# Rotating the keys of an attention block straight from PSUM, with VectorE forming the cosine product

## The diff under test

ScalarE no longer copies banks 3 and 4 to `straight`; it copies the 256 context columns only, and `k_copied` counts one step a head. VectorE's shuffle reads the two banks directly, and so does a new VectorE product with the cosines, which writes `straight`. GpSimd's `key_cos` is gone. The first transposes of a head wait for the new product (`k_cos`).

```diff
@@ transposes @@
                 pe.wait_ge(diff_done, 2 * g + 2)
-                pe.wait_ge(k_copied, min(2 * (g + 2), 2 * HEADS))
+                pe.wait_ge(k_cos, min(g + 2, HEADS))
@@ queries @@
-            pe.wait_ge(k_copied, 2 * h + 2)
+            pe.wait_ge(k_copied, h + 1)
@@ key_copy (ScalarE) @@
-            nc.scalar.activation(straight[:].rearrange("p (b n) -> p b n", b=2), ps[:, 3:5, :],
-                                 ACT.Copy).then_inc(k_copied, 1)
             nc.scalar.activation(turned[:, L:LT], ps[:, 5, 0:LC], ACT.Copy).then_inc(k_copied, 1)
@@ key_high (ScalarE) @@
-            act.wait_ge(k_copied, 2 * h + 2)
+            act.wait_ge(k_copied, h + 1)
@@ GpSimd @@
-        def key_cos(h):
-            pool.wait_ge(k_swapped, h + 1)
-            if h == 0:
-                pool.wait_ge(rope_in, 32)
-            nc.gpsimd.tensor_mul(straight[:], straight[:], rope[:, 0, :]).then_inc(k_cos, 1)
...
-        key_cos(0)
         split_low(("k", 1))
...
-            key_cos(h)
             if h < HEADS - 1:
                 split_low(("k", h + 1))
@@ key_rope (VectorE) @@
-            dve.wait_ge(k_copied, 2 * h + 2)
-            nc.vector.stream_shuffle(turned[:, 0:L], straight[:], MASK_HALF_SWAP).then_inc(k_swapped, 1)
+            raw = ps[:, 3:5, :].rearrange("p b n -> p (b n)")
+            dve.wait_ge(k_ready, h + 1)
+            if h > 0:
+                dve.wait_ge(k_hi_done, 2 * h)
+            nc.vector.stream_shuffle(turned[:, 0:L], raw, MASK_HALF_SWAP).then_inc(k_swapped, 1)
             if h == 0:
                 dve.wait_ge(rope_in, 32)
+            nc.vector.tensor_mul(straight[:], raw, rope[:, 0, :]).then_inc(k_cos, 1)
             dve.wait_ge(k_swapped, h + 1)
             nc.vector.tensor_mul(turned[:, 0:L], turned[:, 0:L], rope[:, 1, :]).then_inc(k_sin, 1)
```

## The program it belongs to

```python
k  = apply_rope((h @ w_k).reshape(B, L, ATT_HEADS, 2, ATT_DK), cos, sin)   # 1024 tokens: rotated
kc = (hc @ w_k).reshape(B, Lc, ATT_HEADS, 2, ATT_DK)                       # 256 context rows: not rotated

def apply_rope(x, cos, sin):
    return x * cos + rotate_half_axial(x) * sin

s = jnp.einsum('bhmqd,bhmkd->bhmqk', qb, k_all).astype(jnp.float32) * (ATT_DK ** -0.5)
p = jax.nn.softmax(s, axis=-1)
a = (p[:, :, 0] - lam * p[:, :, 1]).astype(v_all.dtype)
return jnp.einsum('bhqk,bhkd->bhqd', a, v_all)
```

## Where the time went without the edit

| what | value |
|---|---|
| time, median of 3 runs (lowest to highest) | 534.87 us (534.8 to 536.13) |
| span of the profiled execution, slowest core | 527.6 us |
| spans of all 8 cores | 521.4 to 527.6 us |
| busy over the span: TensorE / VectorE / ScalarE / GpSimd | 88% / 66% / 47% / 32% |
| TensorE busy, 185 to 225 us (keys of head 3) | 40.00 of 40 us, granted clock 1.00 |
| TensorE busy, 120 to 150 us (keys of head 1) | 24.34 of 30 us, granted clock 0.83 |
| start of the key shuffle for head 2 / 3 / 4 | 163.62 / 203.17 / 243.06 us |
| start of the first transposes for head 3 / 4 | 206.12 / 245.95 us |
| GpSimd's cosine product (L706) at 121.52 us | 3.39 us |
| GpSimd's subtraction for the next key weights (L700) at 124.87 us | 2.42 us |
| ScalarE's copy of the token columns (L535) at 116.66 us | 1.01 us |
| VectorE's 158-column query product (L834) at 91.29 us, GpSimd idle | 0.32 us |

### Its profile

How to read it: one execution, slowest core, us unless ns; L and a number is a source line. 1 busy time by engine, 2 the same in 40 slices (tenths; PEclk the granted TensorE clock), 3 DMA queues, 4 the chain that set the end, 5 groups by cost and what they waited for, 6 DMA issues and landing times. The chain is left out here.

```text
span 527.6 us, 7911 instructions; the slowest of 8 cores (521.4 to 527.6 us)
## 1 busy us (share of the span) xinstructions
PE 465.0 (88%) x3140; PEld 428.5 (81%) x3140; DVE 345.9 (66%) x452; ACT 250.4 (47%) x450; POOL 171.4 (32%) x116
## 2 busy tenths in 40 slices
PE   2398979996999999999999999999978979999293
PEld 2397879785889789979989979989858969999292
DVE  0365547569688777797777787756533453969934
ACT  2566553334523723733723733724623146758522
POOL 1667453024045015055015055013013035754113
PEclk9998989997899999999999999999987999999688
DMA  6999791144174030366030354021078355997001
GB/s 204 313 258 305 215 295 41 41 132 156 71 200 160 0 137 26 121 179 180 1 131 30 121 171 148 1 81 41 2 259 277 111 208 151 270 241 218 0 2 40
DMA packets 21205, 73.09 MB, mean 139 GB/s; under 512 B 2736, under 2 KB 4144, under 8 KB 21040
## 3 DMA queue, kind: packets, MB, share of 16 engines
q1 hardware_dynamic: 21168, 72.58, 45.1%
HBM read 72.05 MB, written 0.52 MB: 138 GB/s over the span
## 5 line engine op out<-in xcount | busy, mean ns | idle before, releaser
L305 PE MATMUL keep_ps<-at_wv_hi,at_h_hi 128*128 128x256 f32 x320 | 92.0, 288 | 1.1 <-ACT at_v L557 1.1
L305 PE MATMUL keep_ps<-at_wv_lo,at_h_hi 128*128 128x256 f32 x320 | 90.8, 284 | 0.0
L305 PE MATMUL keep_ps<-at_wv_hi,at_h_lo 128*128 128x256 f32 x320 | 90.8, 284 | 0.0
L584 ACT ACTIVATE at_prob<-keep_ps,at_peak 79x1280 f32<-79x1280 f32 x32 | 42.5, 1327 | 88.9 <-DVE at_peak L786 49.0
L711 POOL TENSOR_SCALAR at_prob<-at_prob,at_weight 79x1280 f32<-79x1280 f32 x16 | 21.4, 1336 | 172.9 <-DVE at_weight L795 172.6
L786 DVE TENSOR_REDUCE at_peak<-keep_ps 79x1 f32<-79x1280 f32 x32 | 47.5, 1486 | 45.3 <-PE keep_ps L335 45.3
L305 PEld LDWEIGHTS keep_ps<-at_wv_hi,at_h_hi 128*128 128x128 f32 x320 | 61.3, 191 | 2.0 <-ACT at_v L557 1.3
L305 PEld LDWEIGHTS keep_ps<-at_wv_hi,at_h_lo 128*128 128x128 f32 x320 | 62.3, 195 | 0.0
L305 PEld LDWEIGHTS keep_ps<-at_wv_lo,at_h_hi 128*128 128x128 f32 x320 | 61.3, 191 | 0.0
L296 PE MATMUL keep_ps<-at_h_hi,at_wk_hi 128*128 128x512 f32 (+1 forms) x192 | 50.6, 373 | 4.5 <-DVE at_h_lo L774 4.5
L1102 PE MATMUL keep_ps<-cf_h,cf_unit 128*128 128x158 f32 (+1 forms) x384 | 50.8, 296 | 3.7 <-ACT cf_h L1263 3.7
(11 more groups left out here) (183 smaller groups left out, 904.8 us busy)
## 6 DMA issues: line engine op xcount, KB each, us to landing
cf_unit<-in_w_f SPq DMA_DIRECT2D x40, 512.0 KB, 5.7
at_unit<-in_mod_t SPq DMA_DIRECT2D x32, 512.0 KB, 5.1
at_unit<-in_w_f SPq DMA_DIRECT2D x16, 512.0 KB, 3.6
st_xs<-in_x_t SPq DMA_DIRECT2D x8, 640.0 KB, 8.0
at_unit<-in_w_scale SPq DMA_DIRECT2D x8, 512.0 KB, 7.5
at_unit<-in_w_shift SPq DMA_DIRECT2D x8, 512.0 KB, 5.9
at_kv_raw<-in_w_k SPq DMA_DIRECT2D x8, 512.0 KB, 5.6
at_kv_raw<-in_w_v SPq DMA_DIRECT2D x8, 512.0 KB, 5.0
```

The lines of the kernel that those rows point to most:

```text
L305: last = nc.tensor.matmul(out, h[:, kt, tok], w[:, kt // 4, cols], start=(kt == 0 and part == 0), stop=(kt == KT - 1 and part == 2))
L584: nc.scalar.activation(prob[0:QROWS, buf, :], ps[0:QROWS, 0:3, :].rearrange("p b n -> p (b n)")[:, 0:LT], ACT.Exp, bias=peak[0:QROWS, s:s ...
```

## On the chip

The edit cost 0.82% of the run time.

The changed kernel is slower: 541.88 us median of 7 runs against 536.13 us for the kernel before, timed beside it; the ratio is 1.0082, 95% interval 1.0056 to 1.0109. Executions in which the cores of one die ran at a lower clock and took longer (three of the seven here) are left out of the ratio and of the times from here on: that leaves 540.4 us for the changed kernel, 4.2 us more than the kernel before.

What follows compares the result with a forecast made beforehand. TensorE was taken to bound the attention stage, busy without a gap from the keys of head 3 on. The terms -1.1 - 2.2 + 1.3 + 0.5 gave -1.5 us, near 533.2 us, between 530.5 and 536.3.

Steps and rivals of the forecast that it cites:

- Head 0 gains 1.1 us: Head 0's key chain loses the copy and the wait for GpSimd, so TensorE's 1.1 us wait goes: minus 1.1 us.
- Head 1 gains 2.2 us: Keys of head 1: about 0.5 us gained if the clock falls again, about 4 if spared; taken as minus 2.2 us.
- 2.5 us of new idling at the transposes: Head 1: transposes may start near 122.8 against 120.25, after shuffle and new product; about 2.5 us of new idle time.
- a shorter query chain: Head 1: query products no longer sit behind GpSimd, so the copy that ended 3.88 us of idling comes about 2.3 us earlier.
- a gain of 0.5 us only: Head 1, case where the granted clock falls again after the idling: the stage gains about 0.5 us.
- Head 2 loses 1.3 us: Head 2: 1.4 us lie between shuffle and transposes, 2.7 are needed: plus 1.3 us.
- Later heads lose 0.1 us each, 0.5 us in all: Heads after 2: 2.9 us there, which GpSimd's subtraction beside VectorE's difference may eat: plus 0.1 each, 0.5 in all.
- The way to slower that the forecast named: GpSimd's subtraction stretches difference and shuffle by 0.5 us in every head, and head 1's clock falls: about 536.5 us.

## Afterwards

### Why the prediction was wrong

The main cause: in the changed kernel GpSimd's subtraction for the next key weights starts just before VectorE's softmax difference (119.44 and 119.51 us), and VectorE stands still until it ends. The difference takes 3.6 to 3.7 instead of 1.55 us in six heads, the shuffle and the cosine product follow it, and TensorE's transposes, which may not overwrite the key banks before that product, wait 12.3 us in all. That this is the cause is shown: with one wait that lets the subtraction start after the difference, and all else of the change left as it is, the kernel took 521.2 us against 532.7 us of the changed kernel and 528.7 us of the kernel before, on one chip. The forecast was 1.5 us faster (from 534.87 us that is 533.4, not the 533.2 written, which decides nothing).

The prediction's steps, one by one:

- Head 0 gains 1.1 us, since the value copy on ScalarE comes sooner: the wait of 1.1 us is gone from the list. The start of head 0's softmax came about 2 to 3 us earlier (medians of 97.7 us before, 95.6 and 94.5 us after), but it moves by several us from core to core, so the size isn't settled.
- Head 1 gains 2.2 us, made of 2.5 us of new idling at the transposes and of a shorter query chain: the interval shrank by 3.2 us (41.6 to 38.4). The parts were other than forecast. The new idling was 4.35 us, not 2.5, for the stretched difference; and the clock did fall after it (0.83 and 0.60 in two stretches of 3 us), to which the forecast gave a gain of 0.5 us only. But before, 3.88 and 1.78 us of idling stood there, with the clock at 0.50 from 127 to 136 us; after, it was back at 1.00 by 130 us. So the number came near with parts that were off either way.
- Head 2 loses 1.3 us: the medians say 1.3 to 1.6 (40.2 to 41.6 and 41.9), but that is luck. The reason given, that 1.4 us lie between shuffle and transposes where 2.7 are needed, was read on one core, the slowest, where VectorE had waited 2.40 us for a late transfer of weights in that head:

```profile
156.21 1.22 DVE L769 SCALAR_TENSOR_TENSOR at_straight<-at_unit,at_row_c 128x1024 f32<-128x1024 f32 x1 [2.40 <-DMA at_unit<-in_mod_t]
```

On the three cores of the kernel before that show no such wait 3.1 us lie there. With the subtraction moved away the transposes of head 2 start without a wait on seven of eight cores (0.55 us on the eighth), and the interval is 39.8 us. What head 2 lost in the changed kernel has the same cause as the loss of the later heads.
- Later heads lose 0.1 us each, 0.5 us in all, since their transposes leave 2.9 us for shuffle and product: this is the step that failed. Heads 3 to 6 lost 1.3 to 1.6 us each, 5.6 to 6.0 us in all; only head 7, for which GpSimd has nothing left to subtract, lost nothing. The slack was as forecast, and the forecast named the right pair of operations, "GpSimd's weight subtraction, now beside VectorE's difference". It sized the meeting at some tenths of a us, where it is the rest of the GpSimd operation and adds 2.1 us to the difference. With the subtraction moved away, head 3's cosine product ends at 199.13 us and the transposes start at 199.79 us without a wait, so 0.66 us of the slack are to spare; 2.1 us more leave a wait of about 1.4 us, and 1.43 us were measured. The way to slower that the forecast named, with 0.5 us a head, had the same fault.

Where the size could have been read: in the kernel before, the query product that takes 0.32 us without GpSimd took 2.46 us and ended at 127.47 us, when GpSimd's subtraction (from 124.87 us, 2.42 us long) had just ended. That row was used for what the change would free, and not for what it would bring about elsewhere. The Trainium skill, page "SBUF — State Buffer", section "SBUF: two separate sides", states it as a lock: of a VectorE operation with two SBUF inputs and a GpSimd operation that reads SBUF, the one that starts first has the shared ports for its whole instruction, and the other fully blocks. The traces agree both ways round: VectorE blocked for 2.1 us when GpSimd was 0.07 us ahead, and GpSimd stretched from 2.4 to 3.42 us, with the difference undisturbed at 1.55 us, where ScalarE's copy was still there and the subtraction came 0.36 us after the difference.

With that term alone put right, the forecast's own sum reads -1.1 - 2.2 + 1.3 + 5.6 = +3.6 us; measured were 532.7 - 528.7 = +4.0 us on the one chip and 540.4 - 536.1 = +4.2 us in the first timing. With head 1's measured -3.2 it reads +2.6 us. Part of the rest may lie in head 2, on cores where the transfer of weights comes late: in the second profile of the changed kernel its interval took 41.2 us on the four cores without such a wait and 41.9 to 44.7 us on the other four, 44.1 us on the slowest. The kernel before was not profiled on that chip, so the rest is not settled.

In the first profile of the changed kernel six cores also had a granted clock of 0.81 in the convolution layer, which cost them about 8 us. This is not what made the change slower: in the profile of its second timing the clock was 1.00 there, and the ratio to the kernel before was 1.0067 (1.0046 to 1.0088), close to the 1.0082 of the first. It was not one execution alone: in all seven of the first timing at least four cores show a mean clock of about 0.93, against 0.95 to 0.96 in the profiled one of the second. The kernel before probably lost the same in that first timing, where it stood at 536.1 us, against 528.7 us later. Its profiled execution, with a span of 527.6 us and a clock of 1.00 in the convolution layer, does not belong to those times: in the seven other profiled executions the time lies 1.7 to 1.9 us above the span, so this one took about 529.4 us, an estimate. The clocks of the timed executions are not on record, and so that stays open.

### What to carry to other kernels

Taking work off an engine lets its next operation start earlier, and the cost lies in what that operation then meets: go through the queue of the relieved engine and ask what runs beside each operation that moves up. Where a VectorE operation with both inputs in SBUF met GpSimd's subtraction, the meeting cost up to the rest of the other's operation, not a share of it, and a few tenths of a us decided who paid: VectorE with GpSimd 0.07 us ahead, GpSimd with VectorE 0.36 us ahead. Where the order matters, write it down with a wait, as here one on the difference (11.5 us). In a stage where TensorE has no idle time, count a new wait in front of it at its full length: gaps of 0.85 us lengthened a head by 0.8 to 1.0 us, gaps of 1.43 us by 1.3 to 1.6 us. And before a slack is read off one core, look at the others: the 1.4 us of head 2 stood on a core with a late transfer, and 3.1 us on those without.

### What the runs showed of the hardware

- An operand in PSUM was no dearer for VectorE than one in SBUF: the shuffle of 128x1024 took 1.28 to 1.35 us from PSUM (1.30 to 1.38 us from SBUF), the product with one PSUM operand 1.20 us (1.23 us).
- That product and the shuffle were not held up by GpSimd: beside a subtraction of 2.38 us, in the version where it starts after the difference, they took 1.20 and 1.32 us, while a product with both operands in SBUF, beside GpSimd in head 0 of the changed kernel, took 2.43 us instead of 1.21. Of a difference and a subtraction that met, the one that started first kept its own time.
- In one profiled execution of the changed kernel 0.81 was the highest granted clock on six cores from about 446 to 450 us to the end, with TensorE busy in all 35.00 us from 450 to 485 us; cores 4 and 5 ran the same work at 1.00. The other profiled execution of the same kernel did not show it.
- A small wait of TensorE can save time: 2.2 us put in front of the transposes of the first head made its interval 2.5 us shorter, as the idling behind it, which is followed by a clock of 0.50, shrank from 3.88 and 1.78 us to 2.33 us.
